# A hybrid decoder layer on one core: the shared order of steps redone, heads in three steps, unread products as entries of the order

**Trace summary.** The page is one execution under the profiler, slowest core; times in us unless marked ns, Lnnn a source line. Parts: engine busy times, 40 slices in busy tenths (PEclk is TensorE's granted clock), DMA queues, the critical chain, the costliest instruction groups (busy, mean ns, idle before and its releaser), DMA issues.

```text
span 582.0 us, 10299 instructions
## 1 busy us (share of the span) xinstructions
PE 532.5 (92%) x3963; PEld 451.4 (78%) x3963; DVE 328.0 (56%) x508; ACT 171.8 (30%) x250; POOL 86.6 (15%) x150
## 2 busy tenths in 40 slices
PE   6979999897899799989897489999999999999997
PEld 5567776674788687677771049889999999999996
DVE  2632479477895666876325335586655664545441
ACT  2201112611134234221102114265434343433420
POOL 6800000000364125861020000000000000000000
PEclk9989998997799999999688779999999999999999
DMA  9995586276067967677515997596756464555201
GB/s 297 306 326 195 147 260 209 73 202 213 20 216 255 361 210 246 224 234 242 176 42 147 379 362 243 172 289 194 241 161 202 149 214 152 175 170 176 77 15 37
DMA packets 98917, 116.52 MB, mean 200 GB/s; under 512 B 6301, under 2 KB 81262, under 8 KB 98854
## 3 DMA queue, kind: packets, MB, share of 16 engines
q1 hardware_dynamic: 94946, 107.56, 57.9%
q0 software_dynamic: 1744, 4.04, 2.5%
q10 hardware_dynamic: 2180, 4.28, 2.1%
HBM read 113.04 MB, written 2.99 MB: 199 GB/s over the span
## 4 chain that ended last, share of the span: by engine, by line
PE 75%; DVE 14%; DMA 4%; ACT 3%; issue 2%; ACTq 1%; SPq 1%; DVEq 0%
PE bank L347 70%; DVE s_all L1064 3%; DVE prod L944 3%; DMA ring<-in_cache_v_dram 2%; DMA ring<-in_ada_w_dram 2%; DVE cv L1154 1%; DVE mats L944 1%; PE bank L398 1%; PE bank L644 1%; DVE rbc L1318 1%; PE bank L555 1%; PE bank L384 1%; DVE smpT L1086 0%; DVE cv L1156 0%; DVE x_nat L944 0%
## 5 line engine op out<-in xcount | busy, mean ns | idle before, releaser
L347 PE MATMUL bank<-a_hi,w_part 128*128 128x264 f32 x832 | 152.1, 284 | 0.7 <-DVE a_lo L1468 0.7
L347 PEld LDWEIGHTS bank<-a_hi,w_part 128*128 128x128 f32 x832 | 128.8, 188 | 1.0 <-issue 0.9
L944 DVE TENSOR_TENSOR w_part<-ring,w_part 128x2048 fp32r<-128x2048 f32 (+1 forms) x36 | 80.3, 2232 | 78.9 <-ACT w_part L1719 78.9
L347 PE MATMUL bank<-a_lo,w_part 128*128 128x264 f32 x416 | 117.9, 283 | 0.0
L1719 ACT ACTIVATE w_part<-ring 128x2048 fp32r<-128x2048 f32 (+1 forms) x36 | 67.2, 1868 | 78.6 <-PE bank L347 76.6
L347 PE MATMUL bank<-hT,ring 128*128 128x264 f32 x352 | 84.3, 399 | 1.7 <-ACT proj L1559 1.7
L347 PEld LDWEIGHTS bank<-hT,ring 128*128 128x128 f32 x352 | 67.8, 196 | 16.1 <-issue 4.5
L347 PEld LDWEIGHTS bank<-a_lo,w_part 128*128 128x128 f32 x416 | 78.4, 188 | 0.1
L347 PE MATMUL bank<-hid_hi,w_part 128*128 128x264 f32 x352 | 64.9, 285 | 0.0
L347 PE MATMUL bank<-ident 128*128 128x128 f32 x436 | 62.1, 300 | 3.0 <-POOLq L1812 1.9
L347 PEld LDWEIGHTS bank<-ident 128*128 128x128 f32 x436 | 57.0, 210 | 8.8 <-issue 5.2
(11 more groups left out here) (353 smaller groups left out, 596.8 us busy)
## 6 DMA issues: line engine op xcount, KB each, us to landing
ring<-in_ada_w_dram SPq DMA_DIRECT2D x24, 1024.0 KB, 8.9
ring<-in_cache_k_dram SPq DMA_DIRECT2D x64, 256.0 KB, 3.7
ring<-in_w_in_dram SPq DMA_DIRECT2D x11, 1024.0 KB, 6.4
ring<-in_w_gate_dram SPq DMA_DIRECT2D x11, 1024.0 KB, 5.5
ring<-in_w_up_dram SPq DMA_DIRECT2D x11, 1024.0 KB, 5.3
ring<-in_cache_v_dram SPq DMA_DIRECT2D x36, 256.0 KB, 3.7
ring<-in_w_down_dram SPq DMA_DIRECT2D x8, 1024.0 KB, 5.2
ring<-in_cache_v_dram ACTq DMA_DIRECT2D x12, 256.0 KB, 7.3
```

The source lines that it names most:

```text
L347: return pe.matmul(out, lhsT, rhs, start=start, stop=stop, skip_group_check=True)
L944: return v.tensor_tensor(out, a, b_, op)
```

**Starting point.**

| what | before |
| --- | --- |
| median of three runs | 582.68 us |
| the profiled execution's own time | 583.75 us |
| its span in the trace | 582.0 us |
| TensorE (PE) busy | 532.5 us (92%) |
| VectorE (DVE) busy | 328.0 us (56%) |
| ScalarE (ACT) busy | 171.8 us (30%) |
| GpSimd (POOL) busy | 86.6 us (15%) |
| chain that ended last | PE 75%, DVE 14%, DMA 4%, ACT 3% |
| data moved | 116.52 MB, mean 200 GB/s |

**Computes.**

```python
mod = silu(c) @ ada_w + ada_b                       # 6 rows of scale, shift, gate
h = rms_norm(x, norm1_w) * (1 + sc1) + sh1
u_pool, q_a, k_a, v_a, q_d, k_d, v_d, z, b, a = split(h @ w_in)
y_pool = pool_mixer(u_pool)                         # trailing windows 2, 4, 8, 16
y_att = softmax(q_a @ [past_k, k_a].T) @ [past_v, v_a]   # 8 heads of 64, blocks of 256
q, k, v = silu(short_conv(q_d, k_d, v_d))           # the convolution
y_dn = gated_delta_rule(q, k, v, g, beta, S0)       # triangular solve per chunk
x = x + g1 * (concat(y_pool, y_att, y_dn) @ w_out)
h2 = rms_norm(x, norm2_w) * (1 + sc2) + sh2
x = x + g2 * ((silu(h2 @ w_gate) * (h2 @ w_up)) @ w_down)
```

**Change tried.** The order is rewritten from the convolution on. `H` is split: `S` (scores, mask, exponentials), `T` (normalise, turn) and `O` (product with the values) are steps of their own for each head. The products that nobody reads are taken out of the functions that the diff shows and become entries `Z6`, `Z3`, `Z15` of the order, into the bank that was opened longest ago and is closed. SyncE asks for all value pages; before, ScalarE asked for the second half of the pages of sequences 5 to 7.

```diff
-    ORDER = ("W1 W2 QS W7 K0 CEXT W8 K1 QSUM W9 K2 QNORM W10 CONV BA AB W3 DSUM K3 W4 DNORM KSUM K4 GN W5 K5 GC KNORM "
-             "GBC KR ROWS KK W6 K6 TI VR L1 K7 KROW W0 K8 M1 VROW N1 L2 K9 M2 TAILS N2 A4 L3 S K10 M3 N3 B4 H0 A5 K11 "
-             "L4 M4 N4 B5 H1 A6 H2 L5 K12 M5 N5 B6 A7 H3 K13 OQ B7 H4 A8 L6 K14 M6 B8 H5 A9 UA K15 B9 H6 POOL OWN XB "
-             "UB DMAX UC XC H7 UD DEXP HE V0 XD V1 MX V2 V3 V4 F0 MW0 V5 V6 MW1 V7 VE MD").split()
+    ORDER = ("W1 W2 QS W7 K0 CEXT W8 K1 QSUM W9 K2 QNORM W10 BA CONV AB W3 DSUM K3 Z6 W4 DNORM KSUM K4 GN W5 K5 GC "
+             "GBC KNORM ROWS KK KR W6 K6 VR TI A4 W0 K7 KROW L1 K8 M1 VROW N1 L2 K9 M2 N2 K10 TAILS L3 S0 M3 N3 B4 T0 "
+             "K11 A5 L4 S1 M4 N4 B5 S2 L5 T1 O0 T2 A6 K12 S3 B6 M5 O1 S4 A7 T3 O2 K13 N5 S5 B7 T4 O3 A8 K14 L6 OQ M6 "
+             "S6 B8 UA T5 O4 A9 K15 B9 O5 POOL XB OWN S7 UB DMAX XC Z3 UC Z15 T6 T7 DEXP O6 O7 UD V0 V1 V2 V3 F0 V4 "
+             "XD MX MW0 V5 V6 MW1 V7 VE MD").split()
...
-    FIRST_SPLIT = 5
...
+            def idle(n):
+
+                b = min((b for b in range(8) if b not in open_banks), key=lambda b: opened_at[b])
+                keep_awake(b, n)
...
             def pool_maps():
-                keep_awake(3, 8)
...
             def att_turn(h):
                 b = opened(f"PT{h}", h % 2)
-                for _ in range((14, 8, 2, 16, 4, 4, 18, 6)[h]):
-                    mm(b[:, 0:P], ident[:, :], ident[:, :])
...
-            def att_head(h):
-                if h + 1 < H:
-                    att_scores(h + 1)
-                att_turn(h)
-                if h >= 1:
-                    att_out(h - 1)
...
             def dn_turn(s):
 
-                if s:
-                    keep_awake(4, 8)
...
             def dn_carry():
-                keep_awake(6, 5)
...
             def own_scores():
                 pe.wait_ge(sem("own_diag"), 1)
-                keep_awake(6, 6)
...
             def page_weights():
-                keep_awake(5, 8)
...
             def page_values(q):
                 if q == 0:
-                    keep_awake(4, 9)
...
             def att_mask(h):
+                if h >= 2:
+                    full(v, f"PT{h - 2}")
...
-                    load_pages(sp, it, range(PGI // 2 if kind == "v" and i[0] >= FIRST_SPLIT else PGI))
+                    load_pages(sp, it, range(PGI))
```

**Effect.** The kernel now needs 3.0% less time.

With the change the kernel takes 565.32 us (median of four runs, 563.69 to 567.84) beside 582.67 us before: ratio 0.9695, 95% interval 0.965 to 0.974, some 17 us. The span of the profiled execution is 561.9 us (it took 563.69 us) where it was 582.0 us.

What follows compares the result with a forecast made beforehand. No engine was held to bind alone from the inverse to the value pages; TensorE and VectorE wait in turn, and the last pages wait for transfers. 582.7 - 6 (that stretch) - 3 (value pages) gave 573.7 us, range 562 to 586 us.

Steps and rivals of the forecast that it cites:

- The stretch shrinks by about 6 us: Delta-rule inverse to first value pages: TensorE and VectorE wait for each other in turn; expected about 6 us shorter.
- Most of the removed products do not come off the end: From the inverse on: an estimated 30 us less TensorE time, most of which filled waits for VectorE, whose work stays.
- One queue moves the same bytes, so some 3 us are gained in the value pages: Value pages: last pages wait for transfers, one asking queue moves the same bytes; about 3 us gained, not 4.17.
- The wait for VectorE ahead of the fourth sequence: Value pages: this 4.17 us wait should go, as the delta output's norm moves behind the fifth sequence.
- The clock as the way to slower: 180 to 270 us: TensorE idles, clock falls below 1.00, work grows 15 to 20 us, about 592 us; slower 0.18.

**Why the prediction was right in direction and half in size.**

The kernel was forecast 9.0 us faster, at 573.7 us, and became 17.4 us faster, at 565.32 us (ratio 0.9695, interval 0.965 to 0.974).

**The main cause.** For the whole gain two things had to come together: an order that leaves TensorE no gap ahead of the first value product, and fewer unread products behind it. The new order with all the old products put back took 576.05 us (ratio 0.988, interval 0.9842 to 0.9919), the new, fewer products in the old order 582.16 us (ratio 0.999, interval 0.9963 to 1.0018), and both together 565.32 us.

By place, the largest part, 13.1 us, where the two profiled spans differ by 20.1 us in all, lies between the own-block scores and the first value product: that stretch went from 33.4 to 20.3 us. Before, TensorE waited there 1.77 and 0.64 us for VectorE, was busy 0.75 of 3.16 us, and then worked 11.21 us at a granted clock of 0.50, which is 1.2 of its 2.4 GHz. After, the products of the states with the queries come ahead of the carry (the products that take the delta rule's state from one chunk to the next) and the spread of the states' update ahead of the own-block scores, TensorE has no gap, and the clock is 1.00 throughout. Swapping just these entries in the kernel before gave 574.76 us (ratio 0.9872, interval 0.9814 to 0.993); the stretch took 25.5 us, 7.9 us less, of which 1.7 us are work moved ahead of it. Filling the gap with eleven more unread products, in the old order, gave 577.63 us (ratio 0.9898, interval 0.9863 to 0.9934) and a stretch of 27.8 us: what took 11.21 us at 0.50 took 7.14 us at 1.00. So what the swap removes is the waits and the half clock behind them; which of its two pairs of entries does more was not tried. The Trainium skill, TensorE: Matmul & The Clock Gate, Part 1: The HAM clock gate, says that the slow clock is the default state and that activity releases it; the trace agrees, with 0.50 behind the gap and 1.00 where the gap was filled. Unread products make the other half of the stretch's gain: with the old ones put back into the new order it took 27.1 us, 6.8 us more, which is 28 more products of 0.24 us, so 6.3 us are left for the order.

**The missing term.** The prediction's sum had 6 us for the inverse and the heads and 3 us for the value pages, and nothing for this stretch. The rows that it rested on ended at 270 us and began again at 316 us; the half clock stood between them, from 281 to 292 us. This is the step that failed most. That the time still fell into the range of 562 to 586 us owes something to luck: part of the missing 13.1 us was set off by the value pages, which lost 4.5 us where 3 us were to be gained.

**"The stretch shrinks by about 6 us."** It is the right mechanism with too small a number: from the decays' sums to the delta values it shrank from 123.5 to 112.8 us, by 10.7 us (the inverse and the heads). VectorE's work there stayed (89.6 and 88.8 us busy) as was held. Two edits reach this stretch, and each alone brings most of it: the new order with the old unread products 9.4 us, the old order with few products 7.5 us. They don't add up. That both remove the same mutual waiting of TensorE and VectorE would explain it, and so would the lower clock without the products (told below); which of the two it is was not shown. Which of the moves inside the new order does it, and what the three separate head steps are worth by themselves, was not tried.

**"Most of the removed products do not come off the end."** Right, and for the old order more than right: without 124 of them net, 30 us of TensorE's time, the kernel before took 582.16 us, ratio 0.999 (interval 0.9963 to 1.0018). What the inverse gained, 7.5 us, was in good part given back behind it: the half clock began earlier, and the stretch up to the first value product took 36.1 instead of 33.4 us. In the new order the same products cost 10.7 us (576.05 beside 565.32 us), most of it, 6.8 us, between the own-block scores and the first value product, where TensorE has no wait left to hide them.

**"One queue moves the same bytes, so some 3 us are gained in the value pages."** This fell. The stretch from the first value product to the output weights grew by 4.5 us, from 44.3 to 48.9 us. The bytes are the same, but SyncE needed 4.3 us to ask for the four pages of 1 MB, about half of it for loading their numbers from the table, and it asked without a break while TensorE waited up to 4.88 us for a transfer. With ScalarE asking for half of the late pages again, the rate went from 297 to 375 GB/s, the stretch to 43.8 us and the kernel to 562.20 us. The Trainium skill, DMA: Bandwidth & Descriptors, Rules for kernel authors, says that spreading transfers over issuing engines gives no bandwidth and only saves issue time; the trace agrees in that issue time was what the second engine saved, and as it was the limit here, the rate rose with it. So this part of the change is a loss of about 5 us of the stretch that the rest hides. The wait for VectorE ahead of the fourth sequence, 4.17 us, did go, but moving the norm gained nothing: in the kernel before with only the end of its order made new, the norm's move in it, and the asking still split, the stretch took 44.0 us beside 44.3 us, and TensorE waited there for transfers instead, up to 5.72 us.

**The clock as the way to slower.** It came true in part. From 180 us to the delta values the mean granted clock was 1.00 before and 0.87 after, and with the old products put back into the new order it was 1.00 again. So the removal of these products from the inverse and the heads of the new order, 84 there or 20 us at 0.24 us, took only 10.9 us off TensorE's busy time (105.5 to 94.7 us), and 1.3 us off the stretch. It did not carry the outcome: the stretch still got shorter, and behind it the same change raised the clock from 0.50 to 1.00 where TensorE's work was the chain.

**What to carry to other kernels.**

Read the granted clock of every stretch before pricing a change of order: a short wait of TensorE can cost more in the half clock behind it than in itself (here some 5 us, an estimate from 11.21 us at 0.50 and 7.14 us at 1.00 with 0.94 us of products more, behind 2.41 us of waits). Unread products were worth their time in that gap, and cost their full price where TensorE had no wait. Price them by place, not by count. And when transfers look like the limit, compare their rate with that of another stretch or kernel and look at the issuing queue: an engine that loads an address for each transfer can be slower than the transfers, here 4.3 us for each 1 MB beside 2.8 us.

**What the runs showed of the hardware that was not expected.**

Asking for four pages of 256 KB whose addresses come from a table cost SyncE 4.3 us, about as much for the four loads of numbers as for the four asks, while the transfers of the same pages ran at 375 GB/s, 1 MB in 2.8 us, once two queues asked. And adding work made a kernel faster: eleven products that nobody reads, 2.7 us of them, took the kernel with the old order from 584.84 to 577.63 us. A short wait does not lower the clock each time, though: behind a wait of 0.78 us for VectorE the same products took 2.05 us in the kernel before and 3.57 us in the one with the two swapped entries.
